# Five of eight slices of the QKV weights rounded and split at the end of the SSD stage

### Which function is being tuned?

```python
proj = h @ w_in
z, xbc, dt_raw = proj[..., :i0], proj[..., i0:i1], proj[..., i1:i2]
q, k, v, f_raw = proj[..., i2:i3], proj[..., i3:i4], proj[..., i4:i5], proj[..., i5:]
...
y, h_fin = ssd_scan(xs * dt[..., None], dt * A, Bm, Cm, h0)
...
F_all = jnp.cumsum(jnp.concatenate([logf_prev.astype(f32), logf], axis=1), axis=1)
o = fox_attention(q, k_all, v_all, F_all[:, p0:], F_all, p0 + jnp.arange(L), jnp.arange(p0 + L))
```

### What does the change do?

The high QKV weights get their place (the same one as before) while the SSD still runs, over that stage's dead low weights. ACT rounds the first five slices in the last SSD step, after its last decay and ahead of its last state output. DVE splits three of them after the decay products of the last step and two at its very end. In the QKV stage three slices remain, TensorE waits for these alone, and the two memsets of DVE stand behind its splits instead of ahead of them.

```diff
@@ -318,6 +318,7 @@
             "x_zeroed", "carry_zeroed", "conv_out", "conv_in", "ssm_in", "ssm_T", "ssm_copied", "ssm_stored", "ssm0_T",
             "ssm0_copied"))
         skip_ready, wb_loaded, conv_first = sem("skip_ready"), sem("wb_loaded"), sem("conv_first")
+        wb_rounded = sem("wb_rounded")
         qh_loaded = sem("qh_loaded")
 
         block = ctx.enter_context(nc.Block())
@@ -615,6 +616,10 @@
             step(LAST, nxt=False)
             ssm_out(1)
             step(NT, nxt=False, front=False)
+            act.wait_ge(proj_done, 3 * NT)
+            act.wait_ge(wb_loaded, 16 * EARLY)
+            for k in range(SPLIT_EARLY):
+                act.activation(qkv_weights.hi[:, k, :], qkv_weights.raw(k), ACT.Copy).then_inc(wb_rounded, 1)
             ssm_out(2)
 
         @block.gpsimd
@@ -637,6 +642,10 @@
 
         @block.vector
         def _(dve):
+            def split_qkv(k):
+                dve.wait_ge(wb_rounded, k + 1)
+                dve.tensor_tensor(qkv_weights.lo(k), qkv_weights.raw(k), qkv_weights.hi[:, k, :].bitcast(F32), ALU.subtract)
+
             def mean_square(i):
                 dve.wait_ge(ssq_ready, i + 2)
                 dve.tensor_scalar(st[:, 1:2], st[:, 0:1], 1.0 / D, EPS, ALU.mult, ALU.add).then_inc(ms_ready, 1)
@@ -704,6 +713,9 @@
                         last = dve.tensor_tensor(mm[:, 4 * g:4 * g + 4, :], seg[:, 4 * g:4 * g + 4, :],
                                                  p_cb[g].unsqueeze(1).to_broadcast([P, 4, P]), ALU.mult)
                     last.then_inc(m_ready, 1)
+                    if isinstance(i, int) and i == NT:
+                        for k in range(SPLIT_EARLY - 2):
+                            split_qkv(k)
                 if front:
                     dve.wait_ge(zx_ready, i * 3 + 1)
                     n = 0
@@ -799,9 +811,12 @@
             last.then_inc(ssm0_copied, 1)
             dve.wait_ge(ssm0_copied, 1)
             step(NT, nxt=False, front=False)
+            for k in range(SPLIT_EARLY - 2, SPLIT_EARLY):
+                split_qkv(k)
 
 
 EARLY = 7
+SPLIT_EARLY = 5
 
 
 class QkvWeights:
@@ -810,7 +825,8 @@
     def __init__(self, nc, ctx, a):
         self.a = a
         self.raw_early, self.lo_early = self.overlay(nc, ctx, "early", EARLY)
-        with nc.sbuf_tensor("b_h_hi", [P, 3, 2, KD, P], F32R) as self.h_hi, nc.sbuf_tensor("b_h_lo", [P, 3, 2, KD, P], F32R) as self.h_lo:
+        with (nc.sbuf_tensor("b_h_hi", [P, 3, 2, KD, P], F32R) as self.h_hi, nc.sbuf_tensor("b_h_lo", [P, 3, 2, KD, P], F32R) as self.h_lo,
+              nc.sbuf_tensor("wb_hi", [P, KD, WB], F32R) as self.hi):
             pass
 
     def overlay(self, nc, ctx, name, slices):
@@ -823,7 +839,7 @@
 
         sb = lambda n, s: ctx.enter_context(nc.sbuf_tensor(n, s, F32R))
         self.h_place = ctx.enter_context(nc.sbuf_tensor("b_h_place", [P, 2, 3, 2, KD, P], F32))
-        self.hi = sb("wb_hi", [P, KD, WB])
+        self.hi_place = ctx.enter_context(nc.sbuf_tensor("wb_hi_place", [P, KD, WB], F32))
         self.raw_late, self.lo_late = self.overlay(nc, ctx, "late", KD - EARLY)
 
     def lo(self, k):
@@ -1046,8 +1062,8 @@
                     out = p_u[b % NB][:, 0:P]
                     pick = lambda h, k: h[:, pairs[0], 0, k, :]
                 for k in range(KD):
-                    if u == 0:
-                        pe.wait_ge(w_split, k + 1)
+                    if u == 0 and k >= SPLIT_EARLY:
+                        pe.wait_ge(w_split, k + 1 - SPLIT_EARLY)
                     last = product3(pe, out, w_hi[:, k, cols], weights.lo(k)[:, cols], pick(h_hi, k), pick(h_lo, k), k == 0, k == KD - 1)
                 last.then_inc(unit_done, 1)
 
@@ -1137,7 +1153,7 @@
                     act.wait_ge(kr_stored[x % 2], 16 * (x // 2))
                 act.activation(k_rows[:, x % 2, :], p_k[x % 2][:], ACT.Copy).then_inc(kr_out, 1)
 
-            for k in range(KD):
+            for k in range(SPLIT_EARLY, KD):
                 if k >= EARLY:
                     act.wait_ge(w_loaded, 16 * (k - EARLY + 1))
                 act.activation(w_hi[:, k, :], weights.raw(k), ACT.Copy).then_inc(w_rounded, 1)
@@ -1151,11 +1167,11 @@
 
         @block.vector
         def _(dve):
+            for k in range(SPLIT_EARLY, KD):
+                dve.wait_ge(w_rounded, k + 1 - SPLIT_EARLY)
+                dve.tensor_tensor(weights.lo(k), weights.raw(k), w_hi[:, k, :].bitcast(F32), ALU.subtract).then_inc(w_split, 1)
             dve.memset(f_ones, 1.0)
             dve.memset(both[0:H, :], 1.0).then_inc(ones_set, 1)
-            for k in range(KD):
-                dve.wait_ge(w_rounded, k + 1)
-                dve.tensor_tensor(weights.lo(k), weights.raw(k), w_hi[:, k, :].bitcast(F32), ALU.subtract).then_inc(w_split, 1)
             dve.wait_ge(ones_set, 1)
             for what, n in program():
                 if what == "cache_f":
```

### Where does the old version spend its time?

How to read it: one execution, slowest core, us unless ns; L and a number is a source line. 1 busy time by engine, 2 the same in 40 slices (tenths; PEclk the granted TensorE clock), 3 DMA queues, 4 the chain that set the end, 5 groups by cost and what they waited for, 6 DMA issues and landing times. The chain is left out here.

```text
span 2545.0 us, 35256 instructions
## 1 busy us (share of the span) xinstructions
PE 2270.0 (89%) x11464; PEld 1763.3 (69%) x11465; DVE 1375.0 (54%) x2803; ACT 980.8 (39%) x1730; POOL 732.2 (29%) x754
## 2 busy tenths in 40 slices
PE   4999999689999699999996999849999999999970
PEld 2899998467778556655654877638888888888850
DVE  2688888621110366666654677652345562435667
ACT  2566665311111145555555433221233451223533
POOL 0001111000000357777773012122323342223330
PEclk8999999799999789999997999969999999999985
DMA  6422221477763645555503644254567884557867
GB/s 221 180 78 87 73 80 57 160 238 252 262 211 112 150 110 105 107 106 104 106 13 125 199 150 133 96 207 92 181 195 244 286 286 118 152 141 237 278 205 280
DMA packets 191554, 408.40 MB, mean 160 GB/s; under 512 B 66490, under 2 KB 73960, under 8 KB 188032
## 3 DMA queue, kind: packets, MB, share of 16 engines
q1 hardware_dynamic: 153968, 272.98, 34.1%
q0 software_dynamic: 26704, 93.99, 13.6%
q10 hardware_dynamic: 10784, 40.18, 4.3%
HBM read 296.57 MB, written 110.53 MB: 160 GB/s over the span
## 5 line engine op out<-in xcount | busy, mean ns | idle before, releaser
L1400 POOL TENSOR_TENSOR c_acc<-c_acc,c_pr 128x512 f32<-128x512 f32 (+3 forms) x320 | 340.3, 1063 | 75.1 <-ACT c_pr L1522 34.3
L1522 ACT ACTIVATE c_pr<-c_ps,neg_f 128x512 f32<-128x512 f32 (+2 forms) x360 | 207.9, 595 | 162.3 <-PE c_ps L1466 155.6
L1552 DVE TENSOR_REDUCE c_mx<-c_pm 128x1 f32<-128x512 f32 (+3 forms) x304 | 178.9, 613 | 57.7 <-PE c_pm L1422 39.9
L257 PE MATMUL p_zx<-wa_hi,ah_hi 128*128 128x432 f32 x408 | 155.0, 380 | 11.3 <-DVE wa_lo L252 6.6
L1422 PE MATMUL c_pm<-c_km,c_q 66*128 66x512 f32 (+1 forms) x336 | 144.2, 445 | 22.7 <-DMA c_km<-f_k 16.3
L257 PE MATMUL x_pd<-x_d_hi,x_m_hi 128*128 128x512 f32 x344 | 141.0, 410 | 12.0 <-DVE x_m_lo L2514 12.0
L1475 PE MATMUL c_po<-c_pr,c_vv 128*64 128x512 f32 (+3 forms) x720 | 151.2, 522 | 0.0
L258 PE MATMUL p_zx<-wa_lo,ah_hi 128*128 128x432 f32 x408 | 149.2, 366 | 0.0
L259 PE MATMUL p_zx<-wa_hi,ah_lo 128*128 128x432 f32 x408 | 149.2, 366 | 0.0
L2427 ACT ACTIVATE x_sg<-x_pg 128x512 f32<-128x512 f32 x42 | 25.1, 599 | 317.4 <-PE x_pg L259 252.3
L629 POOL TENSOR_TENSOR yskip<-xs,params 128x512 f32<-128x512 f32 x17 | 26.4, 1552 | 416.8 <-ACT xs L558 416.8
(11 more groups left out here) (394 smaller groups left out, 5705.0 us busy)
## 6 DMA issues: line engine op xcount, KB each, us to landing
x_raw_g<-in_w_gate_dram SPq DMA_DIRECT2D x32, 1024.0 KB, 7.3
x_raw_u<-in_w_up_dram SPq DMA_DIRECT2D x32, 1024.0 KB, 7.8
x_raw_d<-in_w_down_dram ACTq DMA_DIRECT2D x30, 1024.0 KB, 8.2
b_wa<-in_w_ada_dram POOLq DMA_DIRECT2D x16, 1024.0 KB, 6.7
c_k<-k_hi SPq DMA_DIRECT2D x14, 672.0 KB, 13.9
h_hi<-ah_hi SPq DMA_DIRECT2D x17, 512.0 KB, 2.6
h_lo<-ah_lo SPq DMA_DIRECT2D x17, 512.0 KB, 3.4
d_mix<-mix SPq DMA_DIRECT2D x17, 512.0 KB
```

The source lines that it names most:

```text
L257: pe.matmul(out, a_hi, b_hi, start=start, stop=False)
L1400: pool.tensor_tensor(acc[:, ci % 2, cols], acc[:, ci % 2, cols], pr[:, i % RING, cols], ALU.add).then_inc(acc_done, 1)
L1522: act.activation(pr[:, n % RING, cols], p_s[n % NPS][:, cols], ACT.Exp, bias=c.neg_f[:, it["h"], it["key"]:it["key"] + 1]).then_inc(exp_do ...
L1552: dve.tensor_reduce(mx[:, u % 2, pc["slot"]:pc["slot"] + 1], src, AX.X, ALU.max).then_inc(mx_done, 1)
```

### What were the times without the change?

| what | value |
|---|---|
| time, median of 3 runs | 2544.89 us (2540.96 to 2545.34) |
| profiled execution, its own time | 2546.67 us |
| its span | 2545.0 us |
| PE busy over the span | 2270.0 us (89%) |
| DVE, ACT busy over the span | 1375.0 us (54%), 980.8 us (39%) |
| granted clock of PE, 470 to 480, 480 to 490, 490 to 500, 500 to 510 us | 0.67, 0.50, 0.76, 1.00 |
| PE busy in the same stretches | 6.07, 0.70, 7.97, 9.30 us |
| one rounding of a slice (ACT), one split (DVE), median | 1.468, 1.753 us |
| the two memsets at the start of the QKV stage (DVE) | 1.76, 0.48 us |
| distance between products of the first unit, at 491.25 and at 501.20 us | 0.43, 0.23 us |

### Faster or slower?

Change in run time: -0.17%.

Over 20 runs of each, the changed kernel took 2539.51 us (median; 2533.99 to 2543.46) and the kernel before 2543.35 us (2539.82 to 2554.73). The ratio is 0.9983, 95% interval 0.9975 to 0.9992: a gain of 0.17%, which on 2543.35 us is 4.3 us (2.0 to 6.4).

A forecast was written before the change was run, and what follows sets the result against it. The prediction took no engine as full where the change acts, only slices handled one behind another. First unit 7 to 9 us and first scan 8.0 us earlier, all behind following, gave 2537.0 us, between 2532.5 and 2541.5.

The forecast's parts named there:

- the 8 us that were worked out: QKV stage: first unit 7 to 9 us and first scan 8.0 us earlier, with everything behind moving along.
- Five slices rounded and split in the SSD's tail cost nothing there: SSD's tail: ACT's 13.06 us idle takes five roundings of 1.47 us, DVE's 5.58 us wait three splits of 5.26 us.
- The first unit of the QKV stage ends 7 to 9 us earlier: QKV stage's start: with three slices left, TensorE ends its first unit at 493.2 to 495.2 us instead of 502.10.
- no engine was full there before: QKV stage's start: ACT rounds and DVE splits eight slices in sequence at about 1.75 us; TensorE follows; no engine is full.
- The first scan of the running sums starts 8.0 us earlier although the two memsets now stand behind the splits: QKV stage: memsets, 2.2 us behind the splits, let the first scan start at about 495.4 us instead of 503.42.
- Everything behind moves as a whole: Rest of QKV stage: sums, loads of modulation weights and TensorE's full stretch move together with first unit and first scan.
- The clock was reckoned with at the start of the stage only: TensorE's first QKV unit: clock rises about 5 us after its start, ending at 493.2 us; all at low clock, 495.2.
- The strongest way to the other side: Late roundings and splits hold up the SSD's tail 9 us or more, clock stays low: about 2551 us; slower by over 0.2%: 0.05.

### Why was the prediction right in its range and wrong in how the gain carries on?

The forecast was 2537.0 us, between 2532.5 and 2541.5, with 0.77 on a gain of over 0.2% and 0.18 on a change within 0.2%. Measured were 2539.51 us and a gain of 0.17% (0.08 to 0.25). The time lies in the range, but the gain of 4.3 us is about half of the 8 us that were worked out, and so just short of the 0.2%. That the time lies in the range says little for the sum: a range of 9 us holds half of the gain as well as the whole, and the forecast started from 2544.89 us, the median of three runs, where 20 runs gave 2543.35.

- *Five slices rounded and split in the SSD's tail cost nothing there.* Right: DVE's idle time of 5.58 us ahead of its last output shrank to 0.47, and the stretch from that output to the next stage is 10.75 us with and without the change.
- *The first unit of the QKV stage ends 7 to 9 us earlier.* Right: 17.10 us became 8.37, 8.73 us less. TensorE's clock was up 3.1 us after its first product there, earlier than the 5 us reckoned with, and what it waited for was the split of the eighth slice, which is loaded only in this stage (landed 4.2 us after its issue): 1.01 us. That no engine was full there before was misread: DVE was busy for 15.69 of the 17.10 us.
- *The first scan of the running sums starts 8.0 us earlier although the two memsets now stand behind the splits.* Right in size: 7.80 us.
- *Everything behind moves as a whole.* This step failed. It took the shift of the units (8.7 us as measured) and that of the sums (7.8 us) as one. The difference of 0.9 us is mostly the memsets', which now run between the last split and the first unit's low part (put ahead again, the scan started 0.74 us earlier), and it is enough to change how the DMA engines are shared. The first load of modulation weights waits for the sums; the first cache unit's stores follow the units. They came 0.20 us behind the load instead of 1.05, and TensorE's first product with those weights came 8.25 us after the load's issue instead of 5.86: its wait grew from 6.20 to 9.44 us (9.57 and 9.32 in two further traces). Of these 3.24 us more, 0.85 are the load's later issue, counted from where TensorE begins to wait, and 2.39 its slower arrival. With those stores held back until the load's first half had landed, it was 5.63 us and the wait 6.81. With the memsets put ahead of the splits again and all else as changed, the stores were 1.09 us behind the load, the wait was 6.10 us, and the kernel took 2534.74 us, ratio to before 0.9958 (0.9942 to 0.9973), against 0.9983 (0.9975 to 0.9992) for the change as it was made.
- *The clock was reckoned with at the start of the stage only.* After the long wait TensorE runs at 0.50, recovers, meets a second, short wait (1.06 us) and in two of three traces fell to 0.50 again for about 5 us: a stretch of 6.70 us took 9.59. The Trainium skill, "TensorE: Matmul & The Clock Gate", section "HAM oscillation — how this bites in real kernels", describes how waits for DMA between bursts of matmuls send the engine back to its half clock. The trace agrees for the 9.44 us wait, behind which the clock was 0.50. That the second fall hangs on the longer first wait is not shown: the kernel before, with its wait of 6.20 us, and one of the three traces of the changed kernel had none, but with the stores held back the wait was 6.81 us and the clock fell a second time all the same (0.62 over 4.5 us).

So the main cause of the measured outcome is a gain of 8.7 us at the head of the QKV stage, of which 3.1 to 3.4 us were given back at one wait for a DMA, made longer by the change itself, and in two of three traces 2.9 us at the clock behind that wait. That the gain itself is whole is shown where that wait is not longer: with the memsets ahead again the wait was 6.10 us and the stage 8.94 us shorter than before. With the modulation products four units later in both kernels, the stage took 359.51 us without the change and 350.72 with it, 8.79 us apart; there a wait of 1.31 us that is left with the change happens to cancel against a higher clock. All these stages are of one trace each.

The strongest way to the other side named in the forecast (the tail held up by 9 us) did not come. The 2551 us given for it do not follow from its terms either: 9 us held up, less the 7 us that the first unit gains at the low clock, would make about 2547. The way that counted, two chains that shift by different amounts and then meet at the DMA engines, was not named at all. The profile before held both halves of it: a wait of 6.20 us for that load, and stores of 512 KB issued 1.05 us behind the load.

### What carries over to other kernels?

When work is taken out ahead of a fork, work out the shift of every branch by itself, and look where the branches meet again: at a shared engine, a DMA queue, a wait. Here 2.4 us of a gain of 8.7 were lost because two transfers stood 0.20 us apart where they had stood 1.05 us apart. And before a small operation is moved behind others "to get it out of the way", see what waits for it: the memsets were not in the way of the last split, which the late load sets, but they were in the way of the sums.

### What did the runs show of the hardware?

- In these traces a difference in lead of under a microsecond decides which of two transfers the DMA engines take first. In the kernel before, the load of modulation weights (two halves of 1 MB, issued by GpSimd) stood 1.05 us ahead of two stores of 256 KB on SyncE's queue, its first product came 5.86 us after the issue, and the two stores took 8.1 and 8.4 us to land. With a lead of 0.20 us the load's first half took 8.2 us and the first store 2.8 us. The DMA issues of the changed kernel at that time (count, KB each, us to landing):

```profile
b_wa<-in_w_ada_dram POOLq DMA_DIRECT2D x1, 1024.0 KB, 8.2
k_hi<-b_hi SPq DMA_DIRECT2D x1, 256.0 KB, 2.8
k_lo<-b_lo SPq DMA_DIRECT2D x1, 256.0 KB, 10.6
```

  The traffic by queue shows how. In the first 2.0 us after the load's issue GpSimd's queue moved 0.05 MB in the kernel before and nothing in the changed one, where SyncE's queue had the engines for itself; in the first 5.0 us it moved 1.00 MB before and 0.58 MB after, and 1.01 MB where the memsets stood ahead of the splits again (lead 1.09 us). What sets which transfer goes first is not shown. GpSimd's issue of one half takes 0.75 us, which lies between the two leads.

  The Trainium skill, "DMA: Bandwidth & Descriptors", section "Issuing engines are not separate DMA queues", says that transfers issued by different engines run on the same 16 DMA engines and interleave; by that rule a transfer in the SyncE queue can slow one in GpSimd's, and the traces agree: 8.25 us with the stores 0.20 us behind the load, 5.63 with the stores held back.
- TensorE's clock fell back to 0.50 after a stretch of 4.47 us (523.00 to 527.47) in which it was busy for 3.17 us and had no single wait above 1.06 us. In another trace of the same program, with 3.15 us busy in 4.28, it stayed up. One program can so differ by 2.9 us from one execution to the next. The traces with a second fall had short waits of 0.94, 1.06 and 1.38 us just ahead, those without one 0.21, 0.85 and 0.90, each time for the third load of these weights; whether that is the cause is not shown.
